# Item sizes, a small gate product and the place of the sigmoids in a two-block transformer kernel

## The edit

- The items of `down_a` and `down_b` have the same number of row tiles in all, but the three-tile items come first and the two-tile items last: 3 3 3 3 3 3 2 2 instead of 3 2 3 3 2 3 3 3, and 3 3 3 3 3 2 2 2 instead of 3 2 3 2 3 2 3 3.
- In the small gate product of the first block (`small1`) the 24 columns are turned back to rows, scaled by the norm on ScalarE, the 16 gate columns are turned again, and the bias `c_gate_b` is added by a product with a row of ones in TensorE; before, the unscaled columns went straight into the second product, and VectorE applied the scale and the bias. The steps of the chain move to other slots: the logits' product two slots later, the exponential and the logarithm on ScalarE one later, the last subtraction on VectorE one later; the summing product stays in its slot.
- The silu on `z` is one instruction over both token tiles, in the last step of the convolution, instead of two in steps 1 and 3.
- The sigmoid of the merge gates is applied where ScalarE empties the accumulators of `merge`, instead of Copy; the eight passes over the gates that were read back are gone, and the multiplications wait for the read-back alone.
- Five of the thirteen steps of the second convolution (0 to 12) stand in other slots: step 5 one later, steps 8, 10, 11 and 12 one earlier.

```diff
--- before.py
+++ after.py
@@ -50,14 +50,20 @@
 FULL = [(0, [0, 1]), (1, [0, 1])]
 
 
+def split_counts(total, items):
+
+    return [total // items + (i < total % items) for i in range(items)]
+
+
+
 def gemm_specs():
     four = [4] * 4
     return [
         ("ckv_k", 1, four, CH), ("ckv_v", 1, four, CH), ("win", 12, four, CH), ("wout_ac", 4, [4] * 3, CH),
         ("wout_b", 4, [4], CH), ("cq", 1, four, CH),
         ("co", 4, [4], CH),
-        ("up_a", 11, four, CH), ("down_a", 4, [3, 2, 3, 3, 2, 3, 3, 3], CH),
-        ("up_b", 10, four, CH), ("up_t", 1, four, CH // 2), ("down_b", 4, [3, 2, 3, 2, 3, 2, 3, 3], CH),
+        ("up_a", 11, four, CH), ("down_a", 4, split_counts(22, 8), CH),
+        ("up_b", 10, four, CH), ("up_t", 1, four, CH // 2), ("down_b", 4, split_counts(21, 8), CH),
         ("win2", 5, four, CH), ("cmp_k", 1, [8] * 4, CHID), ("cmp_v", 1, [8] * 4, CHID),
         ("z", 2, four, CH), ("win2g", 6, four, CH),
         ("merge", 8, four, CH), ("pa", 4, [4] * 2, CH), ("pb", 4, [4] * 2, CH), ("wo", 4, four, CH),
@@ -1081,9 +1087,11 @@
         tsum = toe_place((A_H, N_H), 2 * TOE + 16, (TOE, TOE))
 
         w_s1 = tt1f[:, 2048:2432]
+        srow = tt1f[:, 2432:2480]
         cols1 = tt1f[0:24, 2480:2736]
+        glt = tt1f[0:C_R, 2480:2736]
         w_g2 = tt1f[0:C_R, 2736:3120]
-        gb = tt1f[:, 3120:3504]
+        gb = tt1f[0:1, 3120:3504]
         fb = tt1f[:, 3504:3512]
         LAW = 16 + 2 * C_KW
         la = tt1f[:, 3512:3512 + LAW]
@@ -1099,7 +1107,7 @@
                 load(e, "toe_tables", tadd[i], t_in[f"toe_add{i}"])
             load(e, "small1", w_s1, t_in["w_small1"])
             load(e, "small1", w_g2, t_in["c_gate_w2"])
-            load(e, "small1", gb, t_in["c_gate_b"].to_broadcast([P, C_KW]))
+            load(e, "small1", gb, t_in["c_gate_b"])
             load(e, "small1", fb, t_in["f_bias"].to_broadcast([P, B_H]))
             load(e, "small1", tri[:], t_in["tri"])
             load(e, "gla", lmask, t_in["lmask"][:, 0:SMALL_L, :])
@@ -1231,9 +1239,10 @@
             for t in range(TT):
                 e.wait_ge(evac[t], g.c + n + 1)
 
-        s1_la, s1_abs, s1_ln, s1_log, s1_cum, s1_split, s1_cols, s1_colc = [
-            sem(n) for n in ("gate_logits", "gate_abs", "gate_ln", "log_gates", "gates_summed", "small1_split",
-                             "small1_columns", "small1_copied")]
+        s1_mm, s1_row, s1_tr, s1_gl, s1_la, s1_abs, s1_ln, s1_log, s1_cum, s1_split, s1_cols, s1_colc = [
+            sem(n) for n in ("small_prod", "small_rows", "gl_turned", "gl_copied", "gate_logits", "gate_abs",
+                             "gate_ln", "log_gates", "gates_summed", "small1_split", "small1_columns",
+                             "small1_copied")]
         s2_split = sem("small2_split")
         QUARTERS = 4
 
@@ -1256,15 +1265,23 @@
                     mm.then_inc(s1_cols, 1)
                 yield
             e.wait_ge(s1_colc, 1)
+            for t in range(TT):
+                mm = pe_.matmul(wk[4][:, S + t * 24:S + (t + 1) * 24], cols1[:, t * P:(t + 1) * P], ident[0:24, 0:24],
+                                start=True, stop=True, is_transpose=True)
+            mm.then_inc(s1_mm, 1)
+            yield
+            e.wait_ge(s1_row, 1)
+            for t in range(TT):
+                mm = pe_.matmul(wk[5][0:C_R, t * P:(t + 1) * P], srow[:, t * 24 + 8:t * 24 + 24], ident[:],
+                                start=True, stop=True, is_transpose=True)
+            mm.then_inc(s1_tr, 1)
+            yield
+            e.wait_ge(s1_gl, 1)
             got(e, "small1", 5)
             for t in range(TT):
-                pe_.matmul(wk[4][:, S + t * 24:S + (t + 1) * 24], cols1[:, t * P:(t + 1) * P], ident[0:24, 0:24],
-                           start=True, stop=True, is_transpose=True)
-            for t in range(TT):
-                mm = pe_.matmul(wk[t][:, 0:C_KW], cols1[0:C_R, t * P:(t + 1) * P], w_g2, start=True, stop=True)
+                pe_.matmul(wk[t][:, 0:C_KW], glt[:, t * P:(t + 1) * P], w_g2, start=True, stop=False)
+                mm = pe_.matmul(wk[t][:, 0:C_KW], ones[0:1, :], gb, start=False, stop=True)
             mm.then_inc(s1_la, 1)
-            yield
-            yield
             yield
             yield
             e.wait_ge(s1_log, 1)
@@ -1292,12 +1309,20 @@
             e.wait_ge(s1_cols, 1)
             act_.activation(cols1, wk[4][0:24, 0:S], ACT.Copy).then_inc(s1_colc, 1)
             yield
+            e.wait_ge(s1_mm, 1)
+            e.wait_ge(scaled, mix.norm.ready)
+            for t in range(TT):
+                ins = act_.activation(srow[:, t * 24:(t + 1) * 24], wk[4][:, S + t * 24:S + (t + 1) * 24], ACT.Copy,
+                                      scale=mix.norm.inv(t))
+            ins.then_inc(s1_row, 1)
+            yield
+            e.wait_ge(s1_tr, 1)
+            act_.activation(glt, wk[5][0:C_R, 0:S], ACT.Copy).then_inc(s1_gl, 1)
             yield
             e.wait_ge(s1_abs, 1)
             act_.activation(la_t, la_t, ACT.Exp)
             e.drain()
             act_.activation(la_t, la_t, ACT.Ln, bias=ones[:, 0:1]).then_inc(s1_ln, 1)
-            yield
             yield
             yield
             e.wait_ge(s1_cum, 1)
@@ -1313,26 +1338,24 @@
             dve_.tensor_tensor(ws1_lo[:], w_s1, ws1_hi[:].bitcast(F32), ALU.subtract).then_inc(s1_split, 1)
             for _ in range(2 + QUARTERS):
                 yield
+            e.wait_ge(s1_row, 1)
             got(e, "small1", 5)
+            for t in range(TT):
+                dve_.tensor_tensor(la[:, t * 8:t * 8 + 8], srow[:, t * 24:t * 24 + 8], fb, ALU.add)
+            yield
+            yield
             e.wait_ge(s1_la, 1)
             for t in range(TT):
-                inv = mix.norm.inv(t)
-                dve_.scalar_tensor_tensor(out=la[:, t * 8:t * 8 + 8],
-                                          in0=wk[4][:, S + t * 24 + C_R:S + (t + 1) * 24], scalar=inv, in1=fb,
-                                          op0=ALU.mult, op1=ALU.add)
-                dve_.scalar_tensor_tensor(out=la[:, 16 + t * C_KW:16 + (t + 1) * C_KW], in0=wk[t][:, 0:C_KW],
-                                          scalar=inv, in1=gb, op0=ALU.mult, op1=ALU.add)
+                dve_.tensor_copy(la[:, 16 + t * C_KW:16 + (t + 1) * C_KW], wk[t][:, 0:C_KW])
             e.drain()
             dve_.scalar_tensor_tensor(out=la_t, in0=la, scalar=-1.0, in1=la, op0=ALU.mult,
                                       op1=ALU.min).then_inc(s1_abs, 1)
             e.drain()
+            yield
             dve_.tensor_scalar(la, la, 0.0, None, ALU.min)
-            yield
-            yield
             e.drain()
             e.wait_ge(s1_ln, 1)
             dve_.tensor_tensor(la, la, la_t, ALU.subtract).then_inc(s1_log, 1)
-            yield
             yield
             yield
         small1 = Steps("small1", small1_pe, small1_act, small1_dve, 7 + QUARTERS, (s1_cum, 1))
@@ -2447,10 +2470,9 @@
                     e.wait_ge(v_done, 2 * p)
                     four = tg[:, 2 * p - 4:2 * p, :]
                     act_.activation(four, four, ACT.Silu).then_inc(v_silu, 1)
-                if p in (1, 3):
+                if p == CONV:
                     chunk_out(e, z, 1)
-                    z_t = z_rows[:, p // 2, :]
-                    act_.activation(z_t, z_t, ACT.Silu)
+                    act_.activation(z_rows, z_rows, ACT.Silu)
                 yield
 
         def conv_dve(e):
@@ -2774,7 +2796,7 @@
             if n >= 2 and t == 0:
                 e.wait_ge(gates_out[n % 2], 16 * (n // 2))
             act_.activation(x[:, t, 1024 + (n % 2) * CH:1024 + (n % 2 + 1) * CH], acc[t][:],
-                            ACT.Copy, scale=ln1.norm.inv(t)).then_inc(evac[t], 1)
+                            ACT.Sigmoid, scale=ln1.norm.inv(t)).then_inc(evac[t], 1)
         merge = Gemm("merge", lhs, 0, gate_ea, None)
         merge.both_act = True
         I_2, I_G = down_b.n * down_b.ipc, down_b.n * down_b.ipc + 36
@@ -2796,8 +2818,8 @@
             (from_(I_2, 7, 8, 9, 11, 12), from_(I_2, 7, 8, 9, 10, 12)), (from_(I_2, 10, 13), from_(I_2, 11, 14)),
             ([I_2 + 17], [I_2 + 18]), from_(I_2, 18, 19), (from_(I_2, 29, 29, 30), from_(I_2, 29, 30, 31)),
             (list(range(n0, n0 + 28)), list(range(n0 + 1, n0 + 29))),
-            (from_(I_G, 17, 18, 19, 20, 21, 21, 22, 23, 24, 24, 25, 26, 27),
-             from_(I_G, 18, 19, 20, 21, 22, 22, 23, 24, 25, 25, 26, 27, 28)),
+            (from_(I_G, 17, 18, 19, 20, 21, 22, 22, 23, 23, 24, 24, 25, 26),
+             from_(I_G, 18, 19, 20, 21, 22, 23, 23, 24, 24, 25, 25, 26, 27)),
             (from_(I_G, 21, 23, 24, 25, 26, 28), from_(I_G, 22, 24, 25, 26, 27, 29)),
             from_(I_G, 27, 28, 29, 30), [I_G + 30],
             (from_(I_G, 31, 31, 32, 32), from_(I_G, 32, 32, 33, 33)), [I_G + 33],
@@ -2873,25 +2895,15 @@
         turn_ob = in_blocks("turn_ob", lambda t, i: pg[:, t, 2048 + i * P:2048 + (i + 1) * P], 8, 0,
```

(24 more changed lines are left out.)

## The computation

```python
# first block: mixer with a low-rank gate, cross attention, FFN with a convolution
proj = rms_norm(x, norm_mix) @ w_in
qa, ka, va, qb, kb, vb, fl, qc, kc, vc, rc, gl = split(proj, PROJ_SPLITS)   # fl: 8 wide, gl: 16 wide
o_a = dilated_mixture_attention(qa, ka, va, rel_table)
o_b = forgetting_attention(qb, kb, vb, fl + f_bias)            # cumsum(log_sigmoid(fl + f_bias)) inside
log_alpha = log_sigmoid(gl @ c_gate_w2 + c_gate_b) / 16        # c_gate_w2: 16 x 384
o_c = gla_chunked(qc, kc, vc, log_alpha)
x = x + concat([o_a, o_b, rms_norm(o_c, c_norm) * silu(rc)]) @ w_out
...                                                            # cross attention
val, gate = split(rms_norm(x, norm_ffn) @ w_up, 2)             # 5504 wide each
x = x + (silu(causal_conv(gate)) * val) @ w_down               # w_down: 5504 x 2048
x = rms_norm(x, norm_final)

# second block: sparse attention and a gated delta rule, merged by gates
nsa..., nsa_gate, gdn_qkv, gdn_z, gdn_a, gdn_b, merge = split(rms_norm(x, ln1_w) @ w_in_2)
qkv = silu(causal_depthwise_conv(gdn_qkv, conv_w))             # 3072 wide
o_b = rms_norm(gated_delta_rule(qkv, ...)) * silu(gdn_z)       # gdn_z: 1024 wide
g_a, g_b = split(sigmoid(merge), 2)                            # 2048 wide each
x = x + (g_a * (o_a @ w_pa) + g_b * (o_b @ w_pb)) @ w_o
x = x + square(relu(rms_norm(x, ln2_w) @ w_up_2)) @ w_down_2
return rms_norm(x, ln_f_w)
```

## Baseline

| | |
|---|---|
| time, median of 3 runs (lowest to highest) | 2872.03 us (2871.79 to 2874.03) |
| the profiled execution: time, span | 2871.79 us, 2870.0 us |
| granted TensorE clock, mean | 0.998 |
| busy: TensorE, weight loads, VectorE, ScalarE, GpSimd | 2823.4, 2347.7, 1630.3, 1394.7, 54.2 us |
| chain that ended last | TensorE 94%, VectorE 2%, ScalarE 1% |
| VectorE `w_lo` (L211) | 968 instructions, 1171 ns mean |
| ScalarE `w_hi` (L205) | 968 instructions, 1011 ns mean |
| TensorE's waits from 1640 to 2120 us | 3.5 us for VectorE's `tg` and `wg` (L2664, L2670), 0.3 us for `gm` (L2890) |
| ScalarE sigmoid passes on `gm` (L2882) | 8 of 1049 ns, 8.4 us; two table loads, 2.6 us |

### Profiler output for the unedited kernel

One profiled execution on the slowest core, in us unless ns is written; L12 is line 12 of the kernel. 1 busy time (PEld: TensorE's weight loads), 2 busy tenths in 40 slices (PEclk: granted clock), 3 DMA queues, 4 the chain that ended last, 5 costly groups with the idle time before them and its releaser, 6 DMA issues.

```text
span 2870.0 us, 36371 instructions
## 1 busy us (share of the span) xinstructions
PE 2823.4 (98%) x13663; PEld 2347.7 (82%) x13663; DVE 1630.3 (57%) x2165; ACT 1394.7 (49%) x2018; POOL 54.2 (2%) x97
## 2 busy tenths in 40 slices
PE   8999999999999999999999999999999999999998
PEld 6887778888888888888888888888888888888886
DVE  4666656565554555555566687566655444445444
ACT  5454545566544444454554475335444443344443
POOL 1001000000000000000000000000000000000000
PEclk9999999999999999999999999999999999999999
DMA  7445444455545655456574445336555555554553
GB/s 276 157 160 194 160 147 169 154 194 187 183 161 190 214 189 185 154 181 215 176 266 149 150 157 176 118 118 243 189 181 185 190 199 196 190 190 177 189 193 129
DMA packets 78631, 519.07 MB, mean 181 GB/s; under 512 B 9592, under 2 KB 9808, under 8 KB 24240
## 3 DMA queue, kind: packets, MB, share of 16 engines
q1 hardware_dynamic: 71616, 487.73, 48.2%
q0 software_dynamic: 6896, 29.70, 2.9%
HBM read 508.98 MB, written 12.35 MB: 182 GB/s over the span
## 4 chain that ended last, share of the span: by engine, by line
PE 94%; DVE 2%; ACT 1%; DMA 1%; DVEq 1%; issue 1%; ACTq 0%; SPq 0%
PE acc L309 28%; PE acc L311 28%; PE acc L310 28%; PE wk L837 1%; PE wk L1937 1%; PE wk L868 1%; DVE w_lo L211 1%; PE wk L2629 1%; PE wk L2620 1%; PE wk L569 1%; PE wk L689 1%; PE wk L2627 1%; ACT w_hi L205 1%; PE wk L851 0%; DMA x<-in_x 0%
## 5 line engine op out<-in xcount | busy, mean ns | idle before, releaser
L211 DVE TENSOR_TENSOR w_lo<-w_raw,w_hi 128x1024 fp32r<-128x1024 f32 (+1 forms) x968 | 1093.3, 1171 | 886.8 <-ACT w_hi L205 885.3
L205 ACT ACTIVATE w_hi<-w_raw 128x1024 fp32r<-128x1024 f32 (+1 forms) x968 | 932.1, 1011 | 1034.6 <-PE acc L311 1021.1
L309 PE MATMUL acc<-w_hi,h_hi 128*128 128x512 f32 (+1 forms) x2336 | 921.9, 395 | 1.6 <-DVE w_lo L211 1.1
L311 PE MATMUL acc<-w_hi,h_lo 128*128 128x512 f32 (+1 forms) x2336 | 907.2, 388 | 0.0
L310 PE MATMUL acc<-w_lo,h_hi 128*128 128x512 f32 (+1 forms) x2336 | 906.6, 388 | 0.0
L309 PEld LDWEIGHTS acc<-w_hi,h_hi 128*128 128x128 f32 x2336 | 439.2, 188 | 94.6 <-issue 6.4
L311 PEld LDWEIGHTS acc<-w_hi,h_lo 128*128 128x128 f32 x2336 | 438.8, 188 | 91.5
L310 PEld LDWEIGHTS acc<-w_lo,h_hi 128*128 128x128 f32 x2336 | 439.3, 188 | 85.9
L309 PE MATMUL acc<-w_hi,f_hi 128*128 128x512 f32 x856 | 334.2, 390 | 1.5 <-DVE w_lo L211 1.4
L311 PE MATMUL acc<-w_hi,f_lo 128*128 128x512 f32 x856 | 333.2, 389 | 0.0
L310 PE MATMUL acc<-w_lo,f_hi 128*128 128x512 f32 x856 | 333.2, 389 | 0.0
(11 more groups left out here) (416 smaller groups left out, 2261.9 us busy)
## 6 DMA issues: line engine op xcount, KB each, us to landing
w_raw<-in_w_up_a SPq DMA_DIRECT2D x76, 1024.0 KB, 4.8
w_raw<-in_w_up_b SPq DMA_DIRECT2D x72, 1024.0 KB, 4.8
w_raw<-in_w_win SPq DMA_DIRECT2D x68, 1024.0 KB, 4.9
w_raw<-in_w_merge SPq DMA_DIRECT2D x32, 1024.0 KB, 4.9
w_raw<-in_w_down_a SPq DMA_DIRECT2D x32, 1024.0 KB, 4.8
w_raw<-in_w_down_b SPq DMA_DIRECT2D x32, 1024.0 KB, 4.8
w_raw<-in_w_win2g SPq DMA_DIRECT2D x24, 1024.0 KB, 4.8
w_raw<-in_w_down_a SPq DMA_DIRECT2D x24, 768.0 KB, 4.2
```

Source lines behind the costliest of these rows:

```text
L205: act_.activation(w_hi[:, s % SPL, a:b], w_raw[:, s % RAW, a:b], ACT.Copy).then_inc(hi_ready, 1)
L211: dve_.tensor_tensor(w_lo[:, s % SPL, a:b], w_raw[:, s % RAW, a:b], w_hi[:, s % SPL, a:b].bitcast(F32), ALU.subtract).then_inc(lo_ready, 1)
L309: pe_.matmul(o, xh, wh, start=kt == 0, stop=False)
L311: mm = pe_.matmul(o, xl, wh, start=False, stop=kt == K - 1)
```

## Timing with the edit

Slower: a run takes 1.0% more time than it did.

The changed kernel took 2901.27 us in the median of four runs (2897.71 to 2906.18) against 2872.59 us before (2871.79 to 2874.03): slower by 28.7 us, a ratio of 1.010 with a 95% interval of 1.0083 to 1.0118. The profiled execution took 2906.37 us with a span of 2904.5 us; before, the span was 2870.0 us. The mean granted TensorE clock fell from 0.998 to 0.993 in the profiled execution, and lay at 0.993 to 0.996 in the others.

A forecast was written before the change was run, and what follows sets the result against it. The prediction took TensorE, 98% busy, to set the end, so it priced added TensorE work and new waits. Its terms, 10 + 5.9 + 1.5 + 0.5, gave +18 us, so 2890 us, between 2880 and 2897.

The forecast's parts named there:

- The order of the down items: Column chunk ends of the down projection: TensorE waits for VectorE's split and addition after a two-tile last item; +10 us.
- The gate chain: First block's small gate product: about 1.9 us of added products and about 4 us more TensorE waiting; +5.9 us.
- The added products: Small gate product, first block: two transposes and two bias products come in on TensorE; about +1.9 us.
- The wait for the last subtraction: Small gate product: exponential and logarithm move later, ahead of ScalarE's next weights and VectorE's split; TensorE waits about 4 us more.
- The second block: Second convolution and merge eviction: +1.5 us for VectorE's steps and +0.5 us for the sigmoid with its table loads.
- new table loads: Sigmoid in the merge eviction: at most +0.8 us, beside -0.3 us for eight passes taken off ScalarE.
- VectorE's double steps in the convolution: Second convolution: three items in a row get two VectorE steps, 5.43 us beside a 2.36 us split; +1.5 us.
- The other side: Chunk ends fit, gate stalls absorbed: +1.9 us products against 3.5 us merge waits, about 2870 us; faster 0.03, within 0.2% 0.05.

## Review

### Why the direction was right and the size too small

**The main cause.** The change makes TensorE wait for engines that had slack before, at three places that do not touch one another. Each part alone on the kernel before cost: the item order of the down projection 7.5 us, the gate chain 8.0 us, the edits in the second block 13.6 us; together 29.1 us, against 28.7 us measured for the whole change. The largest single wait, 4.83 us, is for an eviction of the merge gates that stands behind ScalarE's queue. Between the two profiled executions, which lie 34.5 us apart, 20.9 us are waits and added work, and 13.6 us are TensorE's clock, which falls to half more often.

**The order of the down items: right in mechanism, 10 us forecast, 7 found.** The prediction said that a chunk that ends with a two-tile item leaves VectorE too little time to split the next item and then empty accumulator 0. The trace of the changed kernel has just these eight waits, 0.9 to 1.6 us long, 9.3 us in all. What it left out is that the waits for the low part of the weights shrink, from 4.8 to 3.1 us with this part alone, so that the waits there grow by 6.9 us; the one of 1.4 us at the head of `down_a`, where the second item now has three tiles, is gone.

**The gate chain: 5.9 us forecast, 4.3 found at full clock, 8.0 in the median.** The added products cost about what was forecast, 1.7 us against 1.9 (the logits' products went from 1.53 to 2.85 us, and a pair of turns of 0.38 us came in). The wait for the last subtraction was forecast at 4 us and is 2.4. The pieces ahead of it were sized rightly (4.5 us for exponential and logarithm with their table loads, 2.36 us for VectorE's split); the overlap was taken too small. With the chain alone, ScalarE was released for this work at 73.28 us and the last subtraction ended 10.5 us later, and TensorE had 8.1 us of products of its own in that time. The bias products play no part in it: without them the wait was the same 2.40 us. What came on top of the 4.3 us, in the median, goes with a lower clock.

**The second block: this is the step that failed, 2 us forecast, 13.6 measured.** The prediction charged at most 0.8 us for new table loads, without saying what sets that bound, 1.5 us for VectorE's double steps in the convolution, and nothing for the moved silu on z. This one term was 11.6 us too small, about what the whole sum missed (28.7 us measured against 18), as the errors of the other two, 2.5 us too much and 2.1 too little, nearly cancel. Of the 13.6 us, 8.7 us are waits that the kernel before does not have; 5.1 us, in the one profiled execution, are clock. Two things were wrong with the waits. The double steps in a row made TensorE wait four times, 3.8 us in all: twice (1.3 and 0.8 us) for VectorE, where its turn now stood in the same slot as the VectorE step that frees the bank, and twice (0.5 and 1.2 us) for copies of ScalarE, which had itself waited for VectorE. And the prediction did not add up ScalarE's queue in the one slot where everything meets: the first eviction of merge for tile 0, the last convolution silu, the silu on z (moved there), copies, a square, and the eviction for tile 1. In the kernel before, 3.7 us passed between the end of the first eviction and the start of the second; in the changed one 8.8 us, and TensorE stood still for 4.83 us. It takes both parts to make it: with the sigmoid alone there was no wait for this eviction, with the moved steps and z alone 2.0 us, with both 4.8 us. The moved steps and the silu on z were not run apart; that silu is 1.90 us of the queue. The sigmoid raises the wait because it lies between silus: ScalarE loads a table before it, after it and before the next one (1.28 us each), while Copy needed none. The Trainium skill, in "ScalarE: Activation LUTs", section "Table sets: the hidden batching unit", says that plain functions such as copy are in every set and advises to group calls by set; this trace agrees, with no load around the Copy evictions before and one on each side of the Sigmoid between silus. The same move also put a load into the delta rule ahead of its exponentials, where TensorE's wait grew from 1.39 to 2.66 us and a wait of 0.65 us behind it went. With the sigmoid alone the kernel took 3.6 us more than before.

**The clock: not in the sum at all.** The profiled execution of the changed kernel had 30.6 us at 1.2 GHz between its start and its end, in six stretches, the one before 3.4 us in one; that is 13.6 us of time. Without it the profiled execution would have taken about 2892.8 us instead of 2906.4, an estimate from these numbers, inside the forecast range (up to 2897 us). Four of the six stretches lie directly behind a wait of TensorE of 1.9 to 4.8 us, three of these waits new or longer. But not each such wait brings a fall: with the gate chain alone the clock stayed at 1.00 behind a wait of 2.39 us in one execution, and with the same chain without its bias products it fell behind a wait of 2.40 us in another. One fall, at 397 us, came in the first block's attention, where neither code nor waits had changed and no wait was over 0.6 us, and one, at 69 us, while TensorE ran narrow products without any wait. What TensorE had just run is alike at both: products on 16 rows and on one row from 67.14 us on, and on 64 and on 8 rows from 395.7 us on. Two kernels with one part of the change each (the chain without its bias products; the moved steps and the silu on z) show a fall of 1.7 us at 1757 and 1759 us, with no wait ahead of it, right behind sixteen products on 8 rows. But with the gate chain alone the products on 16 rows and on one row ran at full clock, and so did the sixteen on 8 rows at 1781.67 us in the changed kernel, so this is a pattern and not a cause that was shown. The Trainium skill, in "TensorE: Matmul & The Clock Gate", section "HAM oscillation — how this bites in real kernels", describes a kernel whose waits for transfers bring the clock down again and again. The fall right behind the wait of 4.83 us agrees with that, though this wait was for ScalarE. What brings the clock down in one execution and not in another stays open: four runs of the changed kernel ranged over 8.5 us and four of the one before over 2.2 us (3.6 and 5.8 us in series of 21 and 18 runs).

**The other side.** The prediction's case for a time of about 2870 us assumed that the chunk ends fit and that the gate chain's stalls are absorbed. Neither did: eight waits at the chunk ends, and one of 2.2 us in the chain. Taking the eight sigmoid passes (8.4 us) off ScalarE removed the 0.3 us that TensorE had waited for them; no other saving from it shows.

### What to carry to other kernels

An average share (ScalarE 49% busy) says nothing of one slot: where an edit moves work of an in-order engine, add up its queue between the two instructions that TensorE waits for, at the slot where all moved pieces meet, table loads included (here 3.7 us became 8.8). A buffer that is emptied behind the preparation of the next item needs a last item longer than both together (here 3.7 us, against 2.72 us of a two-tile item); put the short items in the middle, not at the end. And a new wait of TensorE of some 2 us was followed by 1.7 or 3.4 us of lost clock in some executions here and not in others, so give the range room for it.

### What the runs showed of the hardware that was not expected

- A switch of ScalarE's table cost 1.28 us and no more in the changed kernel: the eviction ends at 1735.93, the load starts at 1735.95 and the silu at 1737.24. The Trainium skill, in "ScalarE: Activation LUTs", section "What ACT_TABLE_LOAD costs", gives 1283 ns for the load, which agrees, and 1380 ns of drain beside it, which this trace does not show; here the measurement decides.
- A table load can run ahead of the wait of its activation. With the sigmoid alone moved into the eviction, the load at 1706.25 ran while ScalarE waited for TensorE, and the eviction at 1708.25 was not late.
- The granted clock falls to half for 3.4 or 6.8 us at a time, and executions of the same kernel differ in their mean clock: the gate chain alone ranged from 2877.2 us (mean clock 0.998) to 2884.4 us (0.995).
